# All token gates ahead of the first expert, five rotating weight slots, pairs of expert blocks throughout, and reordered loads and stores around the projection

### What is the reference?

```
z   = x @ W_in                                   # x: 1032 rows x 1024
y   = rms_norm([conv(z), latent attention(z), mLSTM(z)])
h1  = LayerNorm(alpha * x + y @ W_out)
moe = for each row the 2 best of 32 experts, weighted:
      (silu(h1 @ e_gate[e]) * (h1 @ e_up[e])) @ e_down[e]
ple = (p @ W_pe) * sigmoid(h1 @ W_pg)            # p: 256 wide
x'  = LayerNorm(alpha * h1 + moe + ple)
```

### What was edited?

- All nine tiles are gated ahead of the experts (`GATED`), and the deferred halves go, on PE, ACT and DVE.
- All five slots rotate from the first expert on (`e % SLOTS`). SP loads slots 3 and 4 as soon as the last gates are read, and their down parts when the last products and the last stores to BASE are done.
- The quads go in pairs from quad 0.
- In layer 1 `load_w(0)` is issued ahead of SP's wait for the gathered rows, and the two gathers count on a semaphore each, so that DVE adds the first rows without a wait for the second.
- At the end of the projection the sample rows' store to Z goes ahead of the last QT store, and the last tile's Y store goes into `first_pair_loaded`, between the loads of the first and the second half of the pair (shown below).

```diff
-SLOTS, FIRST_SLOTS, FIRST_TURNS = 5, 3, 15
+SLOTS, FIRST_SLOTS = 5, 3
-EARLY, DEFERRED = (0, 1, 2, 3, TP, 4), (5, 6, 7)
+GATED = (0, 1, 2, 3, TP, 4, 5, 6, 7)
 def slot_of(e):
-    return e % FIRST_SLOTS if e < FIRST_TURNS else (FIRST_SLOTS + e - FIRST_TURNS) % SLOTS
+    return e % SLOTS
-BATCHES = [[q] for q in range(HALVES)] + [list(range(q, min(q + 2, QUADS))) for q in range(HALVES, QUADS, 2)]
+BATCHES = [list(range(q, min(q + 2, QUADS))) for q in range(0, QUADS, 2)]
...
                 load_down(2)
+                sp.wait_ge(g_done, 2 * NT)
+                for e in range(FIRST_SLOTS, SLOTS):
+                    load_gate_up(e)
+                sp.wait_ge(base_ready, NT)
+                load_down(3)
+                for s in range(2):
+                    sp.wait_ge(base_stored[s], 16 * len(range(s, NT, 2)))
+                load_down(4)
...
                     if q:
                         pe.wait_ge(xT_dve, 2 * q)
                     else:
-                        pe.wait_ge(sig_done, 2 * len(EARLY))
+                        pe.wait_ge(sig_done, 2 * NT)
...
                 rows_turned(0)
-                deferred_gate(0)
                 rows_turned(1)
...
                     if q < 2:
-                        pe.wait_ge(mul_done, len(EARLY))
+                        pe.wait_ge(mul_done, NT)
...
+                def values_of_chunk_stored(u):
+                    sp.wait_ge(y_ready, u + 1)
+                    sp.dma_start(d["Y"][rows(u), CONVW + H * VD:], y[:, :]).then_inc(y_stored, 16)
                 def first_pair_loaded():
...
                     first.load_qk(sp, d, 0)
+                    values_of_chunk_stored(TP - 1)
                     sp.wait_ge(turned, 2 * NT)
...
                 load(0)
                 if not entry:
-                    sp.wait_ge(rows_in, 32 * NT * (layer - 1) + 32)
+                    load_w(0)
+                    sp.wait_ge(rows_in[1], 16 * NT * (layer - 1) + 16)
...
+                    if t == LAST:
+                        sp.wait_ge(z_ready, NZ * LAST + SBANKS)
+                        sp.dma_start(d["Z"][PAD + SEQ:PAD + SEQ + DECB], z[0:DECB, LAST % 2, :]).then_inc(z_stored[LAST % 2], 16)
                     if is_chunk(u):
                         sp.wait_ge(qT_out, 2 * u + 2)
...
                     if not entry:
-                        dve.wait_ge(rows_in, 32 * NT * (layer - 1) + 32 * (t + 1))
                         for i, r in ((0, r1), (1, r2)):
+                            dve.wait_ge(rows_in[i], 16 * NT * (layer - 1) + 16 * (t + 1))
                             STT(acc, r[:, :], w_tok[:, i, t:t + 1], acc, ALU.mult, ALU.add).then_inc(added, 1)
```

More of the change, by code:

```diff
@@ L323, in stream_project_prepare @@
         loaded, z_stored, y_kept = ph.sem2("loaded"), ph.sem2("z_stored"), ph.sem2("y_kept")
-        rows_in = d["sw"]["rows_in"]
+        rows_in = [d["sw"][f"rows_in{k}"] for k in range(2)]
         w_loaded = [ph.sem(f"w_loaded{n}") for n in range(NZ)]
@@ L451, in _ @@
                         first_pair_loaded()
[L452 to L457, removed]
+                    if 0 <= u < TP - 1:
+                        values_of_chunk_stored(u)
                 sp.wait_ge(c_stored, 32 * NT)
@@ L2122, in _ @@
                 load_gate_up(2)
-                sp.wait_ge(base_ready, EARLY.index(TP) + 1)
+                sp.wait_ge(base_ready, GATED.index(TP) + 1)
                 load_down(2)
+                sp.wait_ge(g_done, 2 * NT)
[6 more added lines that the diff above has]
+                load_down(4)
                 todo = []
                 ends = batch_ends()
-                late = ends["down", HALVES - 2] + 0.2
-                for e in range(FIRST_SLOTS, NE):
+                for e in range(SLOTS, NE):
                     was = before_in_slot(e)
-                    free = [ends[what, last_quad(was)] if was is not None else late for what in ("gate_up", "down")]
+                    free = [ends[what, last_quad(was)] for what in ("gate_up", "down")]
                     todo.append((max(free[0], ends["gate_up", first_quad(e)] - 0.6 - LEAD), 0, load_gate_up, e))
@@ L2138, in _ @@
                         sp.wait_ge(tp_done, 2 * (n - XSLOTS) + 2)
[L2139 to L2144, removed]
                     elif kind == 0:
@@ L2297, in embeddings @@
                     last.then_inc(e_done, 1)
[L2299 to L2316, removed]
                 pe.wait_ge(step.loaded, 192)
@@ L2354, in _ @@
                 embeddings(1)
-                for i in range(2, len(EARLY)):
-                    if EARLY[i] < TP:
+                for i in range(2, NT):
+                    if GATED[i] < TP:
                         gates(i, 0)
@@ L2359, in _ @@
                         pe.wait_ge(r_ready, 2)
[L2360 to L2361 removed]
+                    p_turned(i)
+                    if GATED[i] < TP:
                         gates(i, 1)
@@ L2499, in load_p @@
                 def load_p(k):
-                    i, late = P_ORDER[k]
-                    act.dma_start(pp[:, k % 2, :], of_layer(d["p_all"], layer)[rows((DEFERRED if late else EARLY)[i])]).then_inc(p_loaded[k % 2], 16)
+                    act.dma_start(pp[:, k % 2, :], of_layer(d["p_all"], layer)[rows(GATED[k])]).then_inc(p_loaded[k % 2], 16)
                 y_copied(0)
@@ L2526, in p_copied @@
                         load_p(k + 2)
[L2527 to L2530, removed]
-                    act.activation(pTd[:, i] if late else pT[:, i % 2], ptp, ACT.Copy).then_inc(pT_ready, 1)
+                    if k >= 2:
+                        act.wait_ge(e_done, k - 1)
+                    act.activation(pT[:, k % 2], ptp, ACT.Copy).then_inc(pT_ready, 1)
                 act.wait_ge(r_steps, 2)
@@ L2541, in stored_base @@
                     act.wait_ge(base_ready, i + 1)
-                    act.dma_start(d["BASE"][rows((EARLY + DEFERRED)[i])], sig[:, i % 2, :]).then_inc(base_stored[i % 2], 16)
+                    act.dma_start(d["BASE"][rows(GATED[i])], sig[:, i % 2, :]).then_inc(base_stored[i % 2], 16)
                 def sigmoid(i, n):
@@ L2591, in _ @@
                         stored_rows(q)
-                    if quads[0] in range(2, HALVES + 1, 2):
-                        stored_base(len(EARLY) + quads[0] // 2 - 1)
                 for q in BATCHES[-1]:
@@ L2929, in _ @@
                 dve.sem_inc(r_ready, 1)
-                for i in range(1, len(EARLY)):
+                for i in range(1, NT):
                     gate(i)
@@ L2954, in _ @@
                         rows_out(q)
-                    if quads[0] < HALVES:
-                        deferred(quads[0])
-                    else:
-                        rows_turned_ahead(quads[0])
+                    rows_turned_ahead(quads[0])
                     for q in quads:
```

69 lines of the change are left out of this document (15 added, 54 removed).

### What does the profiler show before the change?

One profiled execution on the slowest core, in us unless ns is written; L12 is line 12 of the kernel. 1 busy time (PEld: TensorE's weight loads), 2 busy tenths in 40 slices (PEclk: granted clock), 3 DMA queues, 4 the chain that ended last, 5 costly groups with the idle time before them and its releaser, 6 DMA issues. The chain is left out here.

```text
span 2396.9 us, 39431 instructions
## 1 busy us (share of the span) xinstructions
PE 2238.1 (93%) x14524; PEld 1161.0 (48%) x14524; DVE 1162.3 (48%) x2954; ACT 729.7 (30%) x1454; POOL 336.6 (14%) x514
## 2 busy tenths in 40 slices
PE   7999997989999999999699999788999999999986
PEld 3555554657455443333255555455655544333333
DVE  3454545765786322222445554566668762222226
ACT  2555554543211111000145554544423011110012
POOL 1021006830000300000100000197000020000012
PEclk9999999999999999999899999999999999999998
DMA  9467117643520969999752422575424147899976
GB/s 353 162 247 263 60 55 200 165 118 121 197 58 5 359 243 376 416 420 416 276 190 94 126 68 62 143 201 135 149 75 151 31 170 294 331 400 421 420 320 251
DMA packets 229640, 511.85 MB, mean 214 GB/s; under 512 B 60614, under 2 KB 138382, under 8 KB 204088
## 3 DMA queue, kind: packets, MB, share of 16 engines
q1 hardware_dynamic: 181192, 385.63, 44.6%
q0 software_dynamic: 27136, 85.62, 10.1%
q10 hardware_dynamic: 21120, 38.07, 4.3%
HBM read 382.90 MB, written 126.32 MB: 212 GB/s over the span
## 5 line engine op out<-in xcount | busy, mean ns | idle before, releaser
L524 PE MATMUL pj_zp<-pj_w,pj_xT 128*128 128x512 f32 (+1 forms) x1280 | 503.8, 541 | 8.7 <-DMA pj_w<-in_w_in 8.6
L524 PEld LDWEIGHTS pj_zp<-pj_w,pj_xT 128*128 128x128 f32 x1280 | 225.4, 192 | 206.5 <-issue 191.4
L2390 PE MATMUL op_bank<-ex_wgu,h 128*32 128x512 f32 x2688 | 298.5, 600 | 11.0 <-DMA ex_wgu<-in_e_up 10.1
L2208 PE MATMUL op_bank<-op_wout,op_hT 128*128 128x512 f32 x512 | 224.9, 597 | 1.5 <-DVE op_hT L2691 1.5
L2390 PEld LDWEIGHTS op_bank<-ex_wgu,h 128*32 128x32 f32 x2688 | 86.6, 111 | 207.5 <-issue 204.5
L2952 DVE TENSOR_TENSOR ex_h<-ex_sil,op_bank 128x256 f32<-128x256 f32 x42 | 17.7, 422 | 348.5 <-ACT ex_sil L2589 348.5
L2208 PEld LDWEIGHTS op_bank<-op_wout,op_hT 128*128 128x128 f32 x512 | 96.7, 192 | 117.2 <-issue 115.1
L2410 PE MATMUL op_bank<-ex_wd,ex_hT 128*32 128x512 f32 x1344 | 149.5, 593 | 2.6 <-DVE ex_hT L2961 1.4
L1283 ACT ACTIVATE at_p<-at_s,at_nmx 128x640 f32<-128x640 f32 (+7 forms) x128 | 94.8, 740 | 160.1 <-DVE at_nmx L1246 159.7
L2589 ACT ACTIVATE ex_sil<-op_bank 128x256 f32<-128x256 f32 x42 | 16.1, 383 | 414.9 <-PE op_bank L2390 414.9
L2280 PE MATMUL op_bank<-op_wpg,op_hT 128*128 128x512 f32 x256 | 112.7, 593 | 0.0
(11 more groups left out here) (496 smaller groups left out, 3451.8 us busy)
## 6 DMA issues: line engine op xcount, KB each, us to landing
ex_wgu<-in_e_gate SPq DMA_DIRECT2D x64, 1024.0 KB, 13.2
ex_wgu<-in_e_up SPq DMA_DIRECT2D x64, 1024.0 KB, 15.3
ex_wd<-in_e_down SPq DMA_DIRECT2D x64, 1024.0 KB, 18.1
h<-scratch_XR SPq DMA_DIRECT2D x42, 512.0 KB, 17.2
scratch_XR<-pj_zero POOLq DMA_DIRECT2D x38, 512.0 KB, 7.8
pj_w<-in_w_in SPq DMA_DIRECT2D x8, 2048.0 KB, 19.0
pc_ckv<-in_cache_ckv SPq DMA_DIRECT2D x200, 64.0 KB, 1.9
cv_cch<-scratch_Z POOLq DMA_DIRECT2D x48, 256.0 KB, 4.3
```

The source lines that it names most:

```text
L524: last = pe.matmul(zp[c % ZB][:, 0:cn], xT[:, t % 2, k, :], w[:, k, c0:c0 + cn], start=(k == 0), stop=(k == KC - 1), skip_group_check=True)
L2208: last = pe.matmul(op[n][:, :], hT[:, t, c, :], wout[:, c, n * 512:(n + 1) * 512], start=(c == 0), stop=(c == KC - 1))
L2390: last = pe.matmul(gu[q % 2][part], xT[q % 2][:, c, part], wgu[s][:, :, c, :], start=(c == 0), stop=(c == KC - 1), skip_group_check=True)
```

### How long did it take before?

| what | value |
|---|---|
| time, median of 3 runs (lowest to highest) | 2402.66 us (2401.33 to 2405.78) |
| time of the profiled execution | 2399.43 us |
| its span, first to last instruction | 2396.9 us |
| PE busy | 2238.1 us, 93% |
| PE's weight loads (beside the matmuls) | 1161.0 us, 48% |
| DVE, ACT, POOL busy | 48%, 30%, 14% |
| moved by DMA | 511.85 MB, mean 214 GB/s |

### What was expected?

PE and the weight loads were both taken as nearly full. Terms 15.0 + 11.4 − 4.0 − 0.5 = +21.9 us took the profiled 2399.43 to 2421.3, or 2424 as a median; range 2410 to 2442 (0.70), slower 0.87.

### What happened to the run time?

Slower: a run takes 1.2% more time than it did.

The changed kernel takes 2428.66 us, the median of 4 runs (2425.12 to 2435.98), against 2401.99 for the kernel before in the same comparison: the ratio is 1.012, with a 95% interval of 1.0103 to 1.0137. By the medians that is +26.7 us, where +22 was forecast. The profiled execution is the longest of the four, 2435.98 us, so its stretches run some 7 us above the median in all.

What follows compares the result with a forecast made beforehand.

Steps and rivals of the forecast that it cites:

- the largest term: Expert stages of both layers: the later weight stream makes them end +15.0 us in layer 1 and +11.4 in layer 0.
- the boundary: Between the layers: weights issued some 8.5 us earlier, first z 2.4 earlier, second piece's wait gone; −4 us, bounds 0 to −7.6.
- the last stores: Projection's end: earlier Y store leaves the end hanging on QT; −0.25 us per layer, −0.5 in all, bounds 0 and −4.
- The start of the stream: Layer 1's expert stage: fourth expert's weights issued at about 2061 us against 2028.55, 32 us later; quad 0 at about 2069.
- The rate: Layer 1's weight stream: 105.4 MB at 415 GB/s take 254.0 us, so the last gate_up part lands at 2317.2.
- (a): Expert stages: five slots let loads keep up, PE is the bound; needs 445 GB/s, gives 2391 us, faster; chance 0.07.
- (d): Expert stages: the stream's rate falls to a share, 358 GB/s, giving 2505 us; chance 0.01.
- The waits: Expert stage, quads 1 to 6: PE waits for weights several us each, some 20 together, with slower gate_ups behind them.
- The tail: End of layer 1's expert stage: 18.7 us from the last gate_up's start to the last down's end, as before.
- Layer 0's sum: Layer 0's expert stage: ends 18.9 + 300.2 − 303.8 later, given as +11.4 us, its 3.6 of waits and half clock hidden.
- Half clock at nothing: Expert stages: PE's lower clock behind waits adds nothing while loads set the pace; taken into the range's upper end.
- rival (c): Expert stages: in-order loads held by slots make PE wait repeatedly, 1.1 to 2.4 us each; 2441 or 2473; chance 0.12 above 2442.

Runs made afterwards that it cites:

- e1: Kernel before with only the expert stage changed (all tiles gated in front, five slots, pairs), projection as before: 2429.27 us, ratio 1.0128.
- h1: Kernel before with only the layer boundary changed (first weight piece ahead of the wait for gathered rows, gathers counted apart): 2397.8 us, ratio 0.9987.
- g2: Kernel before with only the reordered last stores of the projection: 2395.21 us, ratio 0.9981.
- e2: Kernel before with only the loads and stores around the projection changed, expert stage as before: 2395.74 us, ratio 0.9979.
- g1: Kernel before with seven tiles gated in front and two deferred, quads 4 and 5 single, slots as before: 2418.4 us, ratio 1.0076.
- f4: Kernel before with the changed projection loads and stores, and layer 1's gains loaded ahead of the first weight piece: 2392.63 us, ratio 0.9974.
- g3: Kernel before with changed projection, gains loaded early, and slots 3 and 4 joining at the thirteenth expert instead of the sixteenth: 2427.0 us.

### Why the prediction held, and where it missed

The sign held, and so did the start of the weight stream and its rate, on which the largest term rests. That term, +26.4 for the two stages, was too small: `e1` measured +31 (27 to 35), its profile has +33, and the profile after has +37.9. That the sum still came close, +26.7 for +22, is in part luck: the boundary did not give what it should, and the last stores gave more than they should, by a way that was not foreseen.

- *The start of the stream* was forecast at about 2061 for the fourth expert and is 2077.12 − 15.71 = 2061.4; the rows' turn at 2063.8 and is 2063.9; quad 0 at 2069 and is 2070.0.
- *The rate* was taken as 415 and is 416 GB/s as the mean from 2079 to 2335.6 us, 419 to 421 from 2120 us on, so rivals (a) at 445 and (d) at 358 are out. "DMA: Bandwidth & Descriptors" of the Trainium skill, section "Specifications", with its limit of 358 GB/s, is contradicted by every window from 2120 to 2330 us. The 435 GB/s that "Perfetto Trace Analysis" of the Trainium skill (section "Roofline") names as a single core's ceiling agree with them: no window read here reaches that.
- *The waits* were forecast in quads 1 to 6, some 20 us together. In layer 1 one of 5.25 stands there, at quad 3; the others are at quads 7, 10 and 16, and all four come to 12.2. In layer 0, and in `e1`, the early waits are at quads 2 and 3 (0.59 and 4.69; 2.42 and 4.15 in `e1`'s layer 1).
- *The tail was mis-sized.* The prediction let the end hang on the last gate_up part, with 18.7 us behind it. With 420 GB/s that would give +12.0 in layer 1, and +21.2 was measured (18.0 in `e1`). That part was issued at 2312.4, landed 23.2 later, at 2335.6, and PE took it at 2339.10 without a wait for it. PE's last wait for weights is at quad 16, at 2290.59, and 67.2 us of PE's work lie behind it; before, the same quad waited last at 2254.04, and 66.8 lay behind it. Quad 16 needs the twenty-seventh expert. By SP's timeline 24 gate_up parts (50.3 MB), 20 down parts (21.0) and 15 quads of rows (7.9) go up to it, with 14 stores of rows and one to BASE (7.9): 87.0 MB, 207.2 us at 420 GB/s. By that load the prediction's sum is 2063.2 + 207.2 + 67.2 − 2320.87 = +16.7, and +18.7 at the mean rate of 416. Which quad waits last is not fixed: in `e1`'s layer 1, with the same stage, quad 16 finds its weights there, and the last wait is 0.33 at quad 19 (2314.00). In neither profile is it quad 20, to which the last gate_up part belongs and on which the prediction let the end hang.
- *Layer 0's sum* is written with 18.9, which would give +15.3; the +11.4 that went into the forecast follows from layer 1's 15.0. Measured are +16.7, and +15.1 in `e1`. That the two stages would become equally long held: 347.0 and 347.9.
- *Half clock at nothing* was the other slip: "as long as loads set the pace" was not so between the waits, where PE set it. The 6.4 us that the lower clock cost in layer 1 are a part of those 21.2, at 1.3 to 1.9 per gate_up, which is rival (c)'s price of 1.1 to 2.4. The section of the Trainium skill cited for it ("HAM oscillation — how this bites in real kernels"), by which the burst behind a wait for data pays, fits three of the four waits for weights here: a slow gate_up followed them. The one of 1.49 us was followed by none, while the one of 1.26 us was.
- *The boundary* was forecast at −4, with the first z 2.4 earlier. The first z came no earlier. The second additions end +2.3 for +1.3, and the gains, which the prediction moved along "by the same 2.7" at no cost, became a wait of 2.52 where DVE had idled 1.31. SP issued them 14.84 behind layer 0's end for 11.17, behind its wait for the second rows, and they landed as fast as before (5.8 us for 5.7). What was left is 1.0 in the profile after and −3.1 (−5.5 to −0.7) by `h1`'s runs.
- *The last stores* were forecast at −0.5 and gave −4.6 (−7.2 to −1.9) by `g2`, beyond the bound of −4 by its middle. QT does hold the end as forecast, so the gain is elsewhere. It made up for the boundary in the sum: −4.5 forecast for both, −5.0 (−7.4 to −2.4) measured by `e2`.

### What carries over to other kernels?

When a stream of weights already runs at the DMA's plateau, work of PE that needs no weights is worth the most between the quads that eat weights fastest; moved in front, it delays the stream's first load, here by 17.2 us for one tile (`g1`) and by 32.9 for three. Look for the load whose arrival PE waits for last, and for what PE still has to do behind it, not for the last load. A list of loads in order is only as early as its most delayed entry: put loads that wait for nothing (here the gains, as in `f4`) ahead of it. And ask of each slot which load it gets and when that is eaten: in `g3` more slots made the load that came next later by 24 us.

### What was not expected of the hardware?

With next to nothing changed in it, the same stretch of attention and the sample rows differs by 6 us between profiles, more than the projection's edits are worth; only repeated runs tell these. And the cost of a load that comes late is not only the wait: in layer 1 the lower clock behind PE's idles cost 6.4 us where the waits for weights grew by 7.5.
